# Expert rows of a retrieval layer fetched by two gathers of 4 KB instead of one of 8 KB, into separate rings

## The diff under test

The joined table is taken apart again into `peer_u` and `peer_v`. Every slot is fetched by two gathers of 128 rows of 4 KB. The same buffer space is divided into 16 half slots: six for `u`, each free once VectorE's dot product has used it, and ten for `v`, each free once TensorE has used it. GpSimd issues a slot's `u` gather and then its `v` gather, each behind its own wait. VectorE waits for the `u` gather alone and TensorE for the `v` gather alone. The eight gathers of the sample rows become sixteen.

```diff
--- before.py
+++ after.py
@@ -1175,6 +1175,7 @@
 PAIRS = 64
 PER_TILE = PH * TOPK
 RING, GRP = 8, 2
+U_RING, V_RING = 6, 10
 NB = RING // GRP
 SLOTS = TILES * PER_TILE
 BATCHES = SLOTS // GRP
@@ -1240,7 +1241,8 @@
         k.idx_s, k.gate_s = sb("expert_idx_sample", [NS, P]), sb("expert_gate_sample", [NS, P])
         k.routed, k.h2_out, k.x1_out = sem("routed"), sem("h2_out"), sem("x1_out")
         self.UV = [sb(f"ex_UV{n}", [P, 2 * D]) for n in range(RING)]
-        self.U, self.V = [r[:, 0:D] for r in self.UV], [r[:, D:2 * D] for r in self.UV]
+        rows = [r[:, b * D:(b + 1) * D] for r in self.UV for b in range(2)]
+        self.U, self.V = rows[0:U_RING], rows[U_RING:U_RING + V_RING]
         self.h2 = [sb(f"ex_h2{b}", [P, D]) for b in range(2)]
         self.y, self.total = sb("ex_y", [P, D]), sb("ex_total", [P, D])
         self.g2, self.fg = sb("ex_g2", [P, D]), sb("ex_fg", [P, D])
@@ -1249,7 +1251,7 @@
         self.rs = sb("ex_rs", [P, 2])
         self.acc = [stack.enter_context(nc.psum_tensor(f"ex_acc{i}", [P, 512], F32)) for i in range(2)]
         self.ident = misc[:, C_ID:C_ID + P]
-        self.landed = [sem(f"uv_landed{r}") for r in range(RING)]
+        self.u_landed, self.v_landed = [sem(f"u_landed{r}") for r in range(U_RING)], [sem(f"v_landed{r}") for r in range(V_RING)]
         self.consts, self.eye_made = sem("consts"), sem("eye")
         self.dotted, self.g_u, self.g_steps, self.g_tanh, self.weighed, self.diag, self.vdone = (sem(n) for n in ("dotted", "g_u", "g_steps", "g_tanh", "w", "diag", "vdone"))
         self.copied, self.scaled, self.x2, self.sq, self.var, self.root, self.y_made = (sem(n) for n in ("copied", "scaled", "x2", "sq", "var", "root", "y"))
@@ -1265,10 +1267,13 @@
         for n in range(self.issued * GRP, end * GRP):
             if n % PER_TILE == 0:
                 pool.wait_ge(self.k.routed, n // PER_TILE + 1)
-            if n >= RING:
-                pool.wait_ge(self.vdone, n - RING + 1)
-            pool.indirect_dma_start(out=self.UV[n % RING][:, :], out_offset=None, in_=self.k.i["peer_uv"],
-                                    in_offset=bass.IndirectOffsetOnAxis(ap=self.k.idx[:, n:n + 1], axis=0)).then_inc(self.landed[n % RING], 16)
+            row = bass.IndirectOffsetOnAxis(ap=self.k.idx[:, n:n + 1], axis=0)
+            if n >= U_RING:
+                pool.wait_ge(self.dotted, n - U_RING + 1)
+            pool.indirect_dma_start(out=self.U[n % U_RING], out_offset=None, in_=self.k.i["peer_u"], in_offset=row).then_inc(self.u_landed[n % U_RING], 16)
+            if n >= V_RING:
+                pool.wait_ge(self.vdone, n - V_RING + 1)
+            pool.indirect_dma_start(out=self.V[n % V_RING], out_offset=None, in_=self.k.i["peer_v"], in_offset=row).then_inc(self.v_landed[n % V_RING], 16)
         self.issued = max(self.issued, end)
 
     def sync(self, sp, q):
@@ -1314,8 +1319,9 @@
                 dve.wait_ge(self.h2_l[i % 2], 16 * (i // 2) + 16)
             for n in range(q * GRP, (q + 1) * GRP):
                 r = n % RING
-                dve.wait_ge(self.landed[r], 16 * (n // RING) + 16)
-                nc.vector.tensor_tensor_reduce(out=self.U[r], in0=self.U[r], in1=self.h2[i % 2][:, :], scale=1.0, scalar=0.0, op0=ALU.mult, op1=ALU.add,
+                u = n % U_RING
+                dve.wait_ge(self.u_landed[u], 16 * (n // U_RING) + 16)
+                nc.vector.tensor_tensor_reduce(out=self.U[u], in0=self.U[u], in1=self.h2[i % 2][:, :], scale=1.0, scalar=0.0, op0=ALU.mult, op1=ALU.add,
                                                accum_out=self.a[:, r:r + 1]).then_inc(self.dotted, 1)
             v = self.span(q)
             dve.wait_ge(self.dotted, (q + 1) * GRP)
@@ -1380,13 +1386,13 @@
             pe.wait_ge(self.copied, 4 * i)
         for n in range((q - 1) * GRP, q * GRP):
             r, j = n % RING, n % PER_TILE
-            pe.wait_ge(self.landed[r], 16 * (n // RING) + 16)
+            pe.wait_ge(self.v_landed[n % V_RING], 16 * (n // V_RING) + 16)
             pe.wait_ge(self.diag, n + 1)
             for half in range(2):
                 rows = slice(64 * half, 64 * half + 64)
                 for b in range(2):
                     c = 64 * ((half + b) % 2)
-                    last = self.nc.tensor.matmul(self.acc[half][c:c + 64, :], self.dg[rows, r, :], self.V[r][rows, b * 512:(b + 1) * 512],
+                    last = self.nc.tensor.matmul(self.acc[half][c:c + 64, :], self.dg[rows, r, :], self.V[n % V_RING][rows, b * 512:(b + 1) * 512],
                                                  start=(j == 0), stop=(j == PER_TILE - 1))
             last.then_inc(self.vdone, 1)
 
@@ -1949,7 +1955,8 @@
             def _(pool):
                 pool.wait_ge(s["idxT"], 1)
                 for n in range(NS):
-                    pool.indirect_dma_start(out=UV[n][:, :], out_offset=None, in_=k.i["peer_uv"], in_offset=bass.IndirectOffsetOnAxis(ap=idxT[:, n:n + 1], axis=0)).then_inc(uvs[n], 16)
+                    pool.indirect_dma_start(out=U[n], out_offset=None, in_=k.i["peer_u"], in_offset=bass.IndirectOffsetOnAxis(ap=idxT[:, n:n + 1], axis=0)).then_inc(uvs[n], 16)
+                    pool.indirect_dma_start(out=V[n], out_offset=None, in_=k.i["peer_v"], in_offset=bass.IndirectOffsetOnAxis(ap=idxT[:, n:n + 1], axis=0)).then_inc(uvs[n], 16)
                 host.pool(pool, LAST_STEP)
 
             @block.sync
@@ -1988,7 +1995,7 @@
                         if part == 0:
                             pe.wait_ge(s["wm"], 1)
                             for n in range(NS):
-                                pe.wait_ge(uvs[n], 16)
+                                pe.wait_ge(uvs[n], 32)
                         for n in range(4 * (part % 2), 4 * (part % 2) + 4):
                             last = nc.tensor.matmul(acc[SL, b, :], wm[:, n, :], V[n][:, b * 512:(b + 1) * 512], start=(n == 0), stop=(n == NS - 1))
                         last.then_inc(s["sum"], 1)
@@ -2022,7 +2029,7 @@
                     elif step[:3] == "dot":
                         n = int(step[3:])
                         dve.wait_ge(s["bc"], n + 1)
-                        dve.wait_ge(uvs[n], 16)
+                        dve.wait_ge(uvs[n], 32)
                         nc.vector.tensor_tensor_reduce(out=U[n], in0=U[n], in1=flat(bc[n % 2]), scale=1.0, scalar=0.0,
                                                        op0=ALU.mult, op1=ALU.add, accum_out=a[:, n:n + 1]).then_inc(s["dots"], 1)
                     elif step == "argument":
@@ -2103,10 +2110,8 @@
     arrays, ins, outs = {}, {}, {}
     for name in INS:
         a = np.ascontiguousarray(inputs[name])
-        if name == "peer_v":
-            continue
-        if name == "peer_u":
-            name, a = "peer_uv", np.concatenate([a[0], inputs["peer_v"][0]], axis=1)
+        if name in ("peer_u", "peer_v"):
+            a = a[0]
         if name == "final_g":
             a = a[None, :]
         arrays["in_" + name] = a
```

## The computation

```python
def one_block(args):          # hb: 128 rows, eb: their experts, gb: their gates
    hb, eb, gb = args
    a = jax.nn.gelu(jnp.einsum('td,thkd->thk', hb, u[eb]))
    return jnp.einsum('thk,thkd->td', (gb * a), v[eb])
x = x + g2 * out              # then a final RMSNorm
```

## The kernel as it stood

| what | value |
|---|---|
| median of three runs | 4922.72 us (4920.2 to 4924.36) |
| the profiled execution's own time | 4932.83 us |
| its span | 4931.0 us |
| TensorE matmul busy | 3543.2 us (72%) |
| VectorE busy | 2380.9 us (48%) |
| GpSimd busy | 1147.6 us (23%) |
| bytes moved by DMA | 1599.02 MB, mean 324 GB/s |
| of those on the gathers' queue (q0) | 1082.52 MB in 149,184 packets |
| gathers of the prompt's slots | 1,024, median 12.5 us from issue to landing |

### One profiled run, no edit

The page is one execution under the profiler, slowest core; times in us unless marked ns, Lnnn a source line. Parts: engine busy times, 40 slices in busy tenths (PEclk is TensorE's granted clock), DMA queues, the critical chain, the costliest instruction groups (busy, mean ns, idle before and its releaser), DMA issues. The chain is left out here.

```text
span 4931.0 us, 47011 instructions
## 1 busy us (share of the span) xinstructions
PE 3543.2 (72%) x16009; PEld 1466.3 (30%) x16009; DVE 2380.9 (48%) x7008; ACT 877.9 (18%) x2460; POOL 1147.6 (23%) x1041
## 2 busy tenths in 40 slices
PE   6899986686577758999966665667666665465555
PEld 1444444443122213444423332222222211111111
DVE  1200004462577783222235554477676678565665
ACT  0100003301122121111122332112211211111211
POOL 0000000000223332221211122233333333344443
PEclk9899997768788879999987887888888888787777
DMA  8776743436799998777778788999999999899998
GB/s 305 269 268 218 259 166 132 138 129 231 307 398 410 409 357 329 280 276 286 267 275 299 287 319 349 394 404 416 416 402 408 398 407 388 361 421 421 419 421 336
DMA packets 373516, 1599.02 MB, mean 324 GB/s; under 512 B 30507, under 2 KB 125227, under 8 KB 237188
## 3 DMA queue, kind: packets, MB, share of 16 engines
q0 software_dynamic: 149184, 1082.52, 54.5%
q1 hardware_dynamic: 209350, 485.09, 27.6%
q10 hardware_dynamic: 14768, 28.73, 1.5%
HBM read 1515.66 MB, written 172.29 MB: 342 GB/s over the span
## 5 line engine op out<-in xcount | busy, mean ns | idle before, releaser
L1389 PE MATMUL ex_acc<-ex_UV,ex_diag 64*64 64x512 f32 x8192 | 1273.6, 748 | 902.7 <-ACT ex_diag L1355 879.8
L1270 POOL DMA_INDIRECT ex_UV<-in_peer_uv,expert_idx x1024 | 1136.5, 1110 | 2985.0 <-PE ex_acc L1389 2335.0
L1318 DVE CUSTOM_DVE_ANT_0 ex_UV<-ex_UV,ex_h 128x1024 f32<-128x1024 f32 x1024 | 1236.5, 1222 | 649.2 <-DMA ex_UV<-in_peer_uv,expert_idx 648.5
L1389 PEld LDWEIGHTS ex_acc<-ex_UV,ex_diag 64*64 64x64 f32 x8192 | 343.0, 156 | 1702.2 <-issue 1665.4
L1899 PE MATMUL p_z<-p_w,p_hT 128*128 128x464 f32 x1344 | 538.0, 557 | 0.0
L408 PE MATMUL z_ps<-win,hT 128*128 128x464 f32 x1344 | 530.0, 555 | 10.1 <-ACT z_stage L382 9.0
L1355 ACT ACTIVATE ex_diag<-ex_eye,ex_w 128x64 f32<-128x64 f32 x1024 | 300.3, 341 | 499.6 <-DVE ex_w L1311 499.0
L1359 ACT ACTIVATE ex_u<-ex_u 128x2 f32<-128x2 f32 x512 | 103.3, 202 | 1484.7 <-DVE ex_u L1324 1467.7
L1311 DVE SCALAR_TENSOR_TENSOR ex_w<-ex_u,ex_ag 128x2 f32<-128x2 f32 x512 | 81.4, 159 | 555.0 <-ACT ex_u L1359 480.0
L1899 PEld LDWEIGHTS p_z<-p_w,p_hT 128*128 128x128 f32 x1344 | 250.8, 190 | 290.8 <-issue 290.8
L1531 PE MATMUL rt_G<-rt_w,rt_Tg 128*128 128x512 f32 (+1 forms) x536 | 275.5, 662 | 85.0 <-DMA rt_w<-in_w_out 67.6
(11 more groups left out here) (341 smaller groups left out, 2850.5 us busy)
## 6 DMA issues: line engine op xcount, KB each, us to landing
out_kv_w_sample<-in_cache_kv_w SPq DMA_DIRECT2D x8, 8188.0 KB, 40.5
win<-in_w_in SPq DMA_DIRECT2D x21, 1856.0 KB, 10.3
p_w<-in_w_in SPq DMA_DIRECT2D x21, 1856.0 KB, 8.1
rt_w<-in_w_out SPq DMA_DIRECT2D x34, 1024.0 KB
rt_w<-in_peer_wq SPq DMA_DIRECT2D x33, 1024.0 KB
rt_w<-in_w_branch_a SPq DMA_DIRECT2D x32, 1024.0 KB
ada<-in_ada_w SPq DMA_DIRECT2D x12, 2048.0 KB
z_scratch<-z_stage ACTq DMA_DIRECT2D x21, 928.0 KB
```

Of the source, the lines that this page charges most:

```text
L1270: pool.indirect_dma_start(out=self.UV[n % RING][:, :], out_offset=None, in_=self.k.i["peer_uv"], in_offset=bass.IndirectOffsetOnAxis(ap=se ...
L1318: nc.vector.tensor_tensor_reduce(out=self.U[r], in0=self.U[r], in1=self.h2[i % 2][:, :], scale=1.0, scalar=0.0, op0=ALU.mult, op1=ALU.add, ...
L1389: last = self.nc.tensor.matmul(self.acc[half][c:c + 64, :], self.dg[rows, r, :], self.V[r][rows, b * 512:(b + 1) * 512], start=(j == 0), s ...
```

## On the chip

The kernel now needs 1.2% more time.

The changed kernel takes 4982.72 us (median of three runs, 4974.68 to 4989.39) against 4922.72 us. The ratio is 1.0117, with a 95% interval of 1.0104 to 1.0131: about 60 us slower. The profiled execution took 4989.39 us, with a span of 4987.6 us.

The account below looks back on a forecast made before the run. DMA engines were taken to bound the slots except from 1750 to 2900 us, GpSimd the last stretch after the change. Losses of 93 us and 38 to 82 us, less filled gaps, left 125 us: 5048 us, between 4960 and 5125.

Parts of the forecast that it names:

- DMA paces the slots, except from 1750 to 2900 us: From 1260 us on: DMA share 1.00, 0.98 and 1.01 in three of four stretches; other engines pace 1750 to 2900 us.
- A 4 KB packet takes 168 ns, so the two earlier full stretches lose 93 us: Two full-DMA stretches before the last: a slot takes 2.69 us instead of 2.52, over 546 gathers 93 us more.
- GpSimd needs 1.13 us for a gather and 0.30 us before the next, and so paces the last stretch at 2.86 us, 82 us more: Last 256 slots: two gathers outlast DMA's 2.69 us, 82 us lost; at the 937 ns median DMA would pace, 38 us.
- Separate rings fill some gaps: Where DMA share is under one: longer value ring and earlier freed dot buffers fill some gaps; 40 us in the faster case.
- 125 us of 130 to 175 remain, 5048 us: Whole kernel: of 130 to 175 us lost, 125 kept after the gaps filled; slower given a chance of 0.86.

## Looking back

### Why the prediction had the right direction and twice the size

**The main cause.** Fetching each slot (one expert choice of 128 rows) in two gathers of 4 KB rows made the kernel 60 us slower (4922.72 to 4982.72 us), mainly because a 4 KB packet takes 161 ns where an 8 KB packet takes 312, and each gather adds a completion packet of 9 ns. A slot therefore holds each DMA engine for 2.594 us instead of 2.505, and for much of the time the DMA engines are what the slots wait for. Over the 576 slots from slot 448 on, where the DMA engines are full, 0.089 us a slot is 51 us, an estimate; these slots took 59 us longer. With VectorE's dot products (the dots) cut to half their length, so that GpSimd was held up less, the split kernel still took 46 us more than the kernel before cut in the same way (4948.19 against 4901.98 us). The Trainium skill, "DMA: Bandwidth & Descriptors", section "The descriptor swizzle", has eight data descriptors and one completion descriptor per engine for a transfer to 128 partitions; the trace agrees, since the gathers' queue held 149,184 packets before and 297,792 after, which is 144 for each of 1,032 further gathers.

**The smaller cause.** GpSimd now issues two gathers a slot. In the last 256 slots, from about 4250 us on, it could no longer keep up: from 4300 to 4800 us two gathers and two gaps took it 2.69 us a slot, and it waited for no buffer. A second, almost empty gather per slot in the old kernel, with no packet shortened, cost 23 us in all (ratio 1.0046, 1.003 to 1.0062), in one execution 10 us in slots 448 to 768 and 9 in the last 256. How the 60 us divide between packets and issues is not measured more closely than this: the pair with half dots keeps the second issue in its split kernel, and by the ratios to the kernel before the split cost 1.1% there against 1.2% with full dots, within the intervals. The two costs are not simply added, as in each stretch the slower of the two engines sets the pace.

**Step by step.**

- *DMA paces the slots, except from 1750 to 2900 us.* Right for the kernel before; after the change GpSimd paced the last stretch. From 1750 to 2900 us nothing was lost on balance: of 14 us lost by slot 256, 10 were given back by slot 320.
- *A 4 KB packet takes 168 ns, so the two earlier full stretches lose 93 us.* This step failed, by the size of its term. The 168 ns came from a straight line through 8 KB at full share and a rate of 264 GB/s at a share of 0.76 in the first stretch. That rate is a mean over several kinds of transfer: it gave about 88 ns for pieces of 1.9 KB, while the records show 76 ns as the median of 1,856 bytes. The same trace also held 4 KB packets of other DMAs, at 159 ns. By them a slot costs about 0.09 us more and not 0.17. Slots 448 to 768 lost 26 us, and the earlier full stretch's loss was mostly given back behind it: 31 us up to slot 768 in place of 93. (The 546 gathers counted for the 93 us included eight of the sample rows, worth 1 us.)
- *GpSimd needs 1.13 us for a gather and 0.30 us before the next, and so paces the last stretch at 2.86 us, 82 us more.* The mechanism was right and the size was not. Its gathers took 1.04 to 1.05 us there, and the stretch lost 33 us. The 1.13 us was a mean of gathers that started whenever a buffer came free: from 4300 to 4800 us 69 of 196 began during a dot and took 1.49 us in the mean, the others 0.95. Issued back to back, 186 of 371 began during a dot, but late in it, and took 1.13 us. That step changes with the pattern: with half the bytes per gather the stretch ran at 2.98 us a slot, with a mean of 1.405 us for the second gather.
- *Separate rings fill some gaps.* Wrong: with the old ring of eight for both halves, each freed only by TensorE, the split kernel took 4981.77 us, the same.
- *125 us of 130 to 175 remain, 5048 us.* Twice too much, for the two terms above; the range of 4960 to 5125 us held the 4982.72.

**The stretching itself.** A gather that starts while a dot runs ends about 0.81 us after the dot's end, in the changed kernel and in the one with half the bytes per gather (there 4702.98 after 4702.17 us, for one), and one begun ahead of the dot takes its usual 0.94 to 0.95 us. With dots of 0.69 instead of 1.22 us the gathers' mean in the last stretch fell from 1.04 to 0.96 us. The Trainium skill, "SBUF — State Buffer", section "SBUF: two separate sides", says that VectorE and GpSimd take a shared pair of ports by an exclusive lock, also where a VectorE operation has two inputs in SBUF and the GpSimd one reads SBUF. The dot has two such inputs and the gather reads its indices there; the trace agrees with the lock as seen from GpSimd. By the same rule a dot that begins during a gather would be held up, and that is not seen: 167 dots began so from 4300 to 4800 us after the change, and they took 1.23 us, no more than the other 18. The runs show the stretching, not what makes it.

**What stays open.** The last 256 slots took 33 us longer after the change, 22 longer when the split kernel kept the old ring, and 18.5 longer when both kernels had half dots, each read from one execution. How much of this the stretched issues make, beside the shorter packets and the sample rows' work at the start of that stretch, was not tried. The longer packets of gathers into 64 partitions have no cause shown here.

### What to carry to other kernels

Where the DMA share is full, price a change of row length by the times of packets of the new size that the trace already holds (4 KB packets of other transfers took 159 ns before the change, the gathers' 161 after it), not by a rate averaged over a stretch with other traffic. Per 4 KB, 161 ns against half of 312, 156, looks small, but it is paid on every packet. Count the issuing engine's fixed cost per gather as well, duration and gap together; at 2 x 1.24 us against 2.5 us of data per slot there is no slack left, and whatever holds the issues up shows in the end time. Splitting the transfer to free its halves earlier gave nothing that shows here: freed together, in the old ring, they took the same 4982 us.

### What was not expected of the hardware

- A gather's issue on GpSimd is almost a fixed cost: 937 ns at the median for 128 rows, 890 for 64 rows, and 857 for 16 rows of 8 bytes.
- Gathers of 64 rows of 8 KB, each into 64 partitions, ran the DMA engines at full share with 239 GB/s instead of 392 from 2900 to 4250 us, with 538 ns per packet at the median instead of 312; the kernel took 6534.44 us.
- Rows of 2 KB were fetched two to a packet of 4 KB: 133,120 gather packets for the same number of gathers that made 264,192 with rows of 4 KB.
- Less DMA work made the last stretch slower. With 2 KB fetched by each gather instead of 4 KB, the last 256 slots took 763.1 us instead of 681.0. As many gathers met a dot, one in two, but those that did took 1.42 us instead of 1.13.
